# Prompt-state sums one chunk behind, and two norms' reciprocal roots as the exp of minus half a logarithm, in an eight-core hybrid decoder layer

## What was changed

In `PK_STEPS` the sum `psu` of a chunk is put one chunk later, between the second x transposes and the B transposes of the next chunk. The second x transposes get a bank of their own (7), so each half waits for the copy of the same half one chunk earlier, and the B transposes wait for the first half's copy alone. The scaled x has two buffers (the second lies over gate scratch that is no longer read), so its writer waits for the sum two chunks earlier; `x_tokp` and `B_tokp` stay single. In the second and the last norm ACT's root and DVE's reciprocal become two ACT operations, a logarithm (with EPS) and an exp scaled by -0.5; `r2` is now the logarithm's event, and a new one, `rb2`, the exp's. Ahead of the down projection's squares ACT does one exp of a single column that nothing uses. DVE waits for the last `rf` alone.

```diff
 PK_STEPS = merge([("pk", n) for n in range(18)],
-                 [s for c in range(9) for s in (("pxt", c, 0), ("pxt", c, 1), ("pbt", c), ("psu", c))])
+                 [("pxt", 0, 0), ("pxt", 0, 1), ("pbt", 0)] +
+                 [s for c in range(1, 9) for s in (("pxt", c, 0), ("pxt", c, 1), ("psu", c - 1), ("pbt", c))] + [("psu", 8)])
...
-        x_tokp, xtailp = vb(R3 + 37584, 2048), vb(R3 + 41680, 2048)
+        x_tokp = vb(R3 + 37584, 2048)
...
+        xtailp = [vb(R3 + 41680, 2048), vb(GS_P, 2048)]
...
-                    if (c, hf) != (0, 0):
-                        e.wait_ge(s_act, at["px_tok", c, 0] if hf else at["pB_tok", c - 1])
+                    if c:
+                        e.wait_ge(s_act, at["px_tok", c - 1, 1] if hf else at["pB_tok", c - 1])
...
-                        m = e.transpose(bankb(6)[0:LP, j * 128:(j + 1) * 128], pXT[:, hf * 8 + j, LP * c:LP * c + LP], identb)
+                        m = e.transpose(bankb(6 + hf)[0:LP, j * 128:(j + 1) * 128], pXT[:, hf * 8 + j, LP * c:LP * c + LP], identb)
...
-                    e.wait_ge(s_act, at["px_tok", c, 1])
+                    e.wait_ge(s_act, at["px_tok", c, 0])
...
-            e.activation(out=rb2, in_=bank(0, 3)[:, 0:T], func=AF.Sqrt, bias=EPS).then_inc(s_act, act("r2"))
+            e.activation(out=rb2, in_=bank(0, 3)[:, 0:T], func=AF.Ln, bias=EPS).then_inc(s_act, act("r2"))
+            own()
+            e.activation(out=rb2, in_=rb2, func=AF.Exp, scale=-0.5).then_inc(s_act, act("rb2"))
...
+            e.activation(out=rsm[:, 0:1], in_=rsm[:, 1:2], func=AF.Exp).then_inc(s_act, act())
             for j in range(16):
...
-                e.activation(out=accf[:, o:o + n], in_=bank(si)[:, 0:n], func=AF.Sqrt, bias=EPS).then_inc(s_act, act("rf", si))
+                e.activation(out=accf[:, o:o + n], in_=bank(si)[:, 0:n], func=AF.Ln, bias=EPS).then_inc(s_act, act())
+                own()
+                e.activation(out=accf[:, o:o + n], in_=accf[:, o:o + n], func=AF.Exp, scale=-0.5).then_inc(s_act, act("rf", si))
...
-                    if c:
-                        e.wait_ge(s_pe, at["psu", c - 1])
+                    if c >= 2:
+                        e.wait_ge(s_pe, at["psu", c - 2])
...
-            e.wait_ge(s_act, at["r2"])
-            recip(rb2, rb2)
-
-            own()
+            e.wait_ge(s_act, at["rb2"])
...
-            for si, (o, n) in enumerate(SEG_Y):
-                e.wait_ge(s_act, at["rf", si])
-                recip(accf[:, o:o + n], accf[:, o:o + n])
-            own()
+            e.wait_ge(s_act, at["rf", 2])
```

More of the change, by code:

```diff
@@ L562, in pe_prog @@
                     for b in range(4):
-                        m = e.matmul(bank(2 + b)[:, :], lhsT=B_tokp[0:LP, (b // 2) * 128:(b // 2) * 128 + 128], rhs=xtailp[0:LP, b * 512:(b + 1) * 512],
+                        m = e.matmul(bank(2 + b)[:, :], lhsT=B_tokp[0:LP, (b // 2) * 128:(b // 2) * 128 + 128], rhs=xtailp[c % 2][0:LP, b * 512:(b + 1) * 512],
                                      start=c == 0, stop=c == 8)
@@ L1050, in act_prog @@
                         e.wait_ge(s_dve, at["pxtail", c - 1])
-                    e.activation(out=x_tokp[0:LP, hf * 1024:hf * 1024 + 1024], in_=bankb(6)[0:LP, :], func=AF.Copy).then_inc(s_act, act("px_tok", c, hf))
+                    e.activation(out=x_tokp[0:LP, hf * 1024:hf * 1024 + 1024], in_=bankb(6 + hf)[0:LP, :], func=AF.Copy).then_inc(s_act, act("px_tok", c, hf))
                 elif st[0] == "pbt":
@@ L1472, in dve_prog @@
                     e.wait_ge(s_act, at["px_tok", c, 1])
-                    if c:
-                        e.wait_ge(s_pe, at["psu", c - 1])
-                    tt(h64(xtailp[0:LP, :]), h64(x_tokp[0:LP, :]), gP["TW"][0:LP, 32 * c:32 * c + 32].unsqueeze(2).to_broadcast([LP, 32, 64]), ALU.mult, "pxtail", c)
+                    if c >= 2:
+                        e.wait_ge(s_pe, at["psu", c - 2])
+                    tt(h64(xtailp[c % 2][0:LP, :]), h64(x_tokp[0:LP, :]), gP["TW"][0:LP, 32 * c:32 * c + 32].unsqueeze(2).to_broadcast([LP, 32, 64]), ALU.mult, "pxtail", c)
             e.wait_ge(s_pe, at["pn"])
```

## The kernel as it stood

| | us |
|---|---|
| median of 3 runs | 3148.7 |
| lowest and highest run | 3144.66, 3151.4 |
| the profiled execution, its own time | 3154.89 |
| span of its slowest core (core 0) | 3153.3 |
| spans of its eight cores | 3119.1 to 3153.3 |

### Profiler output for the unedited kernel

One profiled execution on the slowest core, in us unless ns is written; L12 is line 12 of the kernel. 1 busy time (PEld: TensorE's weight loads), 2 busy tenths in 40 slices (PEclk: granted clock), 3 DMA queues, 4 the chain that ended last, 5 costly groups with the idle time before them and its releaser, 6 DMA issues.

```text
span 3153.3 us, 44891 instructions; the slowest of 8 cores (3119.1 to 3153.3 us)
## 1 busy us (share of the span) xinstructions
PE 2714.4 (86%) x16788; PEld 1577.3 (50%) x16943; DVE 1489.4 (47%) x1870; ACT 961.4 (30%) x1932; POOL 155.4 (5%) x298
## 2 busy tenths in 40 slices
PE   5987797899777889968867778999999999999994
PEld 5444465455344556535434454445555555456662
DVE  5552255555334665544425453356666666611114
ACT  2341232354224555523333332222222222200000
POOL 0000000000000000000000000000000000000000
PEclk9998997899898999989988999999999999999997
DMA  7331254337995333458987676844344434244443
GB/s 183 52 69 27 63 116 76 73 66 142 242 227 127 83 84 83 87 132 206 215 221 176 166 181 154 190 105 73 71 71 72 73 71 71 39 107 92 99 86 133
DMA packets 132835, 362.92 MB, mean 115 GB/s; under 512 B 33648, under 2 KB 50680, under 8 KB 129674
## 3 DMA queue, kind: packets, MB, share of 16 engines
q0 software_dynamic: 42048, 152.37, 29.3%
q1 hardware_dynamic: 79918, 188.76, 20.8%
q10 hardware_dynamic: 10656, 18.91, 2.4%
HBM read 417.88 MB, written 94.46 MB: 162 GB/s over the span
## 4 chain that ended last, share of the span: by engine, by line
PE 70%; DMA 15%; DVE 7%; issue 3%; ACT 2%; SPq 2%; DVEq 0%; ACTq 0%
PE ps L487 35%; PE ps L498 13%; PE ps L979 11%; DMA s_ssd<-arena 5%; DMA s_C<-arena 4%; DVE arena L1359 4%; PE ps L710 3%; DVE arena L1362 2%; PE ps L880 2%; DMA arena<-vsp 2%; DMA arena<-xpre 1%; SPq L1987 1%; PE ps L477 1%; DMA hms<-arena 1%; SPq L1985 1%
## 5 line engine op out<-in xcount | busy, mean ns | idle before, releaser
L487 PE MATMUL ps<-arena 128*128 128x512 bf16 (+3 forms) x6681 | 1113.8, 325 | 28.7 <-DVE arena L1576 9.6
L487 PEld LDWEIGHTS ps<-arena 128*128 128x128 bf16 x6816 | 570.3, 98 | 571.9 <-issue 31.1
L498 PE MATMUL ps<-arena 128*114 128x512 bf16 (+2 forms) x2775 | 667.5, 393 | 18.0 <-ACT arena L1044 8.2
L1362 DVE SCALAR_TENSOR_TENSOR arena<-arena,pps 128x1184 f32<-128x1184 f32 (+5 forms) x309 | 436.7, 1417 | 311.5 <-ACT arena L1339 82.4
L498 PEld LDWEIGHTS ps<-arena 128*114 128x114 bf16 (+2 forms) x2784 | 367.2, 135 | 256.1 <-issue 52.8
L1359 DVE TENSOR_TENSOR arena<-arena 114x456 bf16<-114x456 f32 (+12 forms) x367 | 354.3, 988 | 272.6 <-ACT arena L1171 110.0
L979 PE MATMUL ps<-arena 128*128 128x384 bf16 x2112 | 346.3, 328 | 8.3 <-DVE arena L1359 8.3
L1359 DVE TENSOR_TENSOR arena<-arena,ps 128x384 f32<-128x384 f32 (+4 forms) x185 | 158.2, 869 | 405.7 <-PE ps L979 263.4
L1895 POOL DMA_DIRECT2D arena<-wu x290 | 153.9, 532 | 2929.5 <-PE ps L487 1174.3
L1359 DVE TENSOR_TENSOR arena<-ps,arena 128x1026 f32<-128x1026 f32 (+3 forms) x224 | 174.4, 811 | 253.3 <-PE ps L487 65.7
L979 PEld LDWEIGHTS ps<-arena 128*128 128x128 bf16 x2112 | 207.5, 98 | 147.0 <-issue 11.7
(11 more groups left out here) (233 smaller groups left out, 1873.6 us busy)
## 6 DMA issues: line engine op xcount, KB each, us to landing
arena<-wu POOLq DMA_DIRECT2D x290, 512.0 KB, 6.2
arena<-st_ssd SPq DMA_DIRECT2D x32, 512.0 KB, 8.7
s_ssd<-arena SPq DMA_DIRECT2D x32, 512.0 KB, 12.3
arena<-st_C SPq DMA_DIRECT2D x32, 512.0 KB, 8.7
s_C<-arena SPq DMA_DIRECT2D x32, 512.0 KB, 10.6
arena<-xres SPq DMA_DIRECT2D x16, 577.0 KB, 9.4
h1s<-arena SPq DMA_DIRECT2D x16, 577.0 KB, 8.6
arena<-h1s SPq DMA_DIRECT2D x16, 577.0 KB, 6.7
```

The lines of the kernel that those rows point to most:

```text
L487: m = e.matmul(bank(b0 + si)[:, 0:n], lhsT=w[:, kc * 128:kc * 128 + 128], rhs=src[:, kc, o:o + n], start=kc == 0, stop=kc == KC - 1)
L498: m = e.matmul(out[0:L, :], lhsT=src[:, kc, off:off + L], rhs=w[:, (kc % 4) * 512:(kc % 4) * 512 + 512], start=kc == 0, stop=kc == KC - 1)
L1362: return e.scalar_tensor_tensor(out=out, in0=a, scalar=s, in1=b, op0=op0, op1=op1).then_inc(s_dve, dve(*ev))
```

## Forecast, written ahead of the run

PE holds 70% of the chain that ended last, so time is won where PE stands still. Loop -38.1, second norm +1.3 and last norm -5.6 give -42.4 us: from the median of 3148.7 to 3106.3, range 3098 to 3118.

## On the chip

New time over old: 0.9841, so faster.

The changed kernel takes 3101.5 us in the median where the kernel before took 3150.05 in the same measurement; the ratio is 0.9841, 95% interval 0.9815 to 0.9868, which is 50 us less (41.6 to 58.3). Each median takes in one slow execution (3382.94 and 3314.25); ratios and intervals leave such runs out. The forecast was 3106.3, in a range from 3098 to 3118. The slowest core of the profiled execution is now core 3, with 3102.1 us; the mean over the eight cores fell from 3132.9 to 3088.8, by 44.1 us. The slowest core stood 20.4 us above the mean in the one trace and 13.3 in the other: that is where 7 of the 51 us between the two spans come from, and it is not the change's doing as far as any run here shows.

A forecast was written before the change was run, and what follows sets the result against it.

The forecast's parts named there:

- The loop: K stage: the new order of steps gains 38.1 us, between 26.8 and 40.5; 8.98 us and a hop per chunk.
- hops: K stage: PE's waits for ACT's copy of B before first x transposes; eight of 0.68 us, 5.4 us lost.
- What I put down to the bank: K stage: the gap between x halves falls from 1.93 to 0.47 us, 1.46 x 9 = 13.1 us gained.
- The three low stretches: K stage: stretches at the lower clock between sums 0 and 8 go with the waits they follow, 6.2 us gained.
- the rivals on it: K stage clock: low stretches stay, 3112.5 us, chance 0.11; or denser loop held at 1.2 GHz, 3183 us, chance 0.02.
- The second norm: Second norm: ACT's table load starts PE's second up block later, 1.3 us lost; the 7.37 us reciprocal saved buys nothing.
- the sign that I had set for it: Second norm, profile after: the second up block starts 5.6 us after PE's pause begins, with a load ahead of L1323.
- an upper bound: Second norm: 1.28 us lost and, as PE pauses longer, as much as 2.6 us more at the lower clock.
- The last norm: Last norm: reciprocals off the path and the table load moved earlier; DVE's outputs start at 3120.00 instead of 3125.58, 5.6 us gained.
- The lower bound: Last norm: gain only 4.1 us if a load remains and the second exp pushes the third logarithm back by 0.2.
- The sum: Whole kernel: loop, second norm and last norm together, -38.1 + 1.3 - 5.6 = -42.4 us.

The follow-up runs named there:

- the run of the old order: The changed kernel with the earlier order of steps but two banks and two buffers, profiled once: 13.65 us a chunk after a first chunk of 11.97.
- The two halves alone: The kernel before with only the k stage changed, then with only both norms changed: ratios to the kernel before 0.9873 and 0.9994.
- the second measurement: The unchanged changed kernel timed again beside the follow-up runs, against the kernel before: 0.9845 (0.9806 to 0.9884), median 3102.33 us.

## Looking back

### Why the prediction was right, and where it missed

*The loop* came out in its parts: hops of 0.68, a chunk of 9.64 (8.98 and the hop make 9.66), the last sum at 324.80 against 324.7. The list of steps alone gives it: without the second buffer nothing is lost and without the second bank 1.4 us, though no run leaves out both at once. What I put down to the bank, 1.46 us in each of nine chunks, is the order's work in eight of them. In the sum this changes nothing, in the telling it does: the two-bank wording of the change is worth 1.4 us.

*The clock.* The three low stretches went with the waits, as the forecast had it, and the rivals on it fell. That they hang on the 3.03 us waits and not on the old stage as a whole is shown by the run of the old order, which kept these waits alone and had more low stretches. In the changed kernel the loop's 80 us, PE busy for 73.4 of them, were granted 1.00, the 2.4 GHz level. The Trainium skill, "TensorE: Matmul & The Clock Gate", section on the clock gate, has a limit that holds a die at 13/16 of the clock once three of its cores run dense matmuls; this trace disagrees in the loop, on each of the eight cores, as the trace before did in the v stage.

*The second norm* lost 1.29 us where I had 1.28, and its reciprocal was worth nothing, as the PE line had said. But the sign that I had set for it did not come: the second block starts 4.87 us after PE's pause begins, not 5.6. I had taken the stores' end as fixed against PE's work; it came 0.74 us sooner after the pause began than in the earlier trace rows, and over the eight cores of the changed kernel the pause runs from 1.73 to 11.39 us. The load's price shows only when it is counted from the end of the wait. The slower block, 0.46 us on these two cores, I had named as an upper bound and left out of the sum. The Trainium skill, "ScalarE: Activation LUTs", section on what a table load costs, counts some 2.66 us for a switch, a drain of 1.38 included; here the logarithm starts 0.01 us behind the 1.28 us load and PE is late by 1.29, so here the measurement decides for the load alone.

*The last norm* won 5.58 us, the amount forecast. Of these the load is worth 0.70, and 4.88 come with the reciprocals' going. The lower bound was wrong: I charged a load left there with its full 1.28 and 0.2 more, and the run without the spare exp shows 0.70.

*The sum.* Forecast -42.4 us, measured -50 (41.6 to 58.3). The two halves alone give 0.9873 x 0.9994 = 0.9867, which is 42 us of 3150. The mean over the cores, which does not hang on the one core that ends last, fell by 44.1 us between the two traces and by 44.7 in the second measurement (3129.1 to 3084.4). Most of the way from 42.4 to there is the clock: I had read the low stretches on one core, where they cost 6.2 us from sum 0 to sum 8, and on the eight cores they cost 5.9 to 9.1. From first tile to last sum the mean over the cores fell by 39.4 us (129.7 to 90.4), where I had 38.1. The rest up to 50 is how far the slowest core stood from the others in the runs compared. It is inside the interval, I have no mechanism to put on it, and that the total still fell into my range owes something to luck.

### What to carry to other kernels

When a side chain of transposes, copies and a product runs between big tiles, put its last step one turn later before adding buffers: each copy then has a tile to hide behind, and a second bank or buffer may turn out to buy nothing. Read whether a slow operation is on the path by who starts next: a reciprocal of 7.37 us beside a matmul block of 10 was free, three of 2.5 us with nothing beside them cost 4.9 us more than the short exps in their place. An operation that needs another table on ACT should have its load triggered where ACT idles; behind a wait on the path it costs its full length, unless the engine ahead still has pieces to deliver.

### What the runs showed of the hardware

I had not expected that a shorter loop could bring the low clock more often. In the kernel before, waits of 1.3 and 3.03 us alternated, and on each core three or four of the first eight 3.03 us waits were followed by slow matmuls. With the 1.3 us waits taken out and the 3.03 us waits kept, PE slowed down behind all of them but the first on five cores (sums of 1.86 instead of 1.02 us on the slowest) and behind every one of the first eight on the other three (tiles of 5.26 to 5.30 instead of 3.62). The chunk took 13.65 us, longer than the 13.46 of an old chunk at full clock. Why the drops became regular no run here shows.
